# A subtraction on VectorE moved behind four additions, and two waits of GpSimd replaced by an earlier one, in the blocks of a squared-ReLU MLP

## The edit

On VectorE the subtraction `p12 - p11` moves from before the four additions 11 to 14 to behind them, just ahead of `low(7)`. On GpSimd the wait for that subtraction (`ff_sq` 8), which stood ahead of `minus(b21, b21, right_sum)`, becomes a wait for `low(6)`, and the wait for `low(7)` behind `minus` is gone. No operation is added or left out.

```diff
@@ mlp_pool, summed_block
                 high(6)
                 right_low(0, right_sum)
                 made(7)
-                pool.wait_ge(ff_sq, blk * 8 + (squares + 8))
+                pool.wait_ge(ff_lo, blk * 9 + (lows + 6))
                 minus(b21, b21, right_sum)
-                pool.wait_ge(ff_lo, blk * 9 + (lows + 7))
                 high(7)
                 right_low(1, b11)
                 high(8)
@@ mlp_dve, summed_block
                 for n in SUMS_FIRST:
                     add(7 + n, n, 0, Y_BANK[n])
                 low(6, a0[:, 1], p11, a0[:, 0])
-                dve.tensor_tensor(p12, p12, p11, ALU.subtract).then_inc(ff_sq, 1)
                 for n in SUMS_FIRST:
                     add(11 + n, 4 + n, 1, Y_BANK[n])
+                dve.tensor_tensor(p12, p12, p11, ALU.subtract).then_inc(ff_sq, 1)
                 low(7, a1[:, 1], p21, a1[:, 0])
                 for n in SUMS_FIRST:
                     add(15 + n, 4 + n, 0, X_BANK[n])
```

## The computation

```python
def _trunk(x, ...):
    for layer in range(DEPTH):                 # DEPTH = 2
        ...                                    # mixer of the layer
        x = x + mix @ w_out[layer]
        h = _rmsnorm(x, norm_ffn[layer])
        x = x + jnp.square(jax.nn.relu(h @ w_ff1[layer])) @ w_ff2[layer]
```

## The kernel as it stood

| what | value |
|---|---|
| device time, median of 3 runs | 3060.47 us |
| lowest and highest of them | 3058.41 and 3064.17 us |
| the profiled execution's own time | 3060.47 us |
| span of the profiled execution | 3058.7 us |
| TensorE matmul busy (PE) | 2898.9 us, 95% |
| VectorE busy (DVE) | 1432.0 us, 47% |
| GpSimd busy (POOL) | 1084.8 us, 35% |
| ScalarE busy (ACT) | 927.7 us, 30% |
| TensorE lines 463 and 618 in the chain that ended last | 42% and 20% of the span |
| line 950 (the subtraction that moves) | 14 times, 1.21 us each |

### Profiler output for the unedited kernel

How to read it: one execution, slowest core, us unless ns; L and a number is a source line. 1 busy time by engine, 2 the same in 40 slices (tenths; PEclk the granted TensorE clock), 3 DMA queues, 4 the chain that set the end, 5 groups by cost and what they waited for, 6 DMA issues and landing times.

```text
span 3058.7 us, 42792 instructions
## 1 busy us (share of the span) xinstructions
PE 2898.9 (95%) x17570; PEld 2688.3 (88%) x17570; DVE 1432.0 (47%) x1967; ACT 927.7 (30%) x1406; POOL 1084.8 (35%) x616
## 2 busy tenths in 40 slices
PE   5999988898999999999999999897899999999998
PEld 5999977687989889998898999886799998899987
DVE  4510226566345466545632410285445454665553
ACT  3421336453222222222223301362232222222222
POOL 1112345133134354444412132383214443544431
PEclk8999999999999999999999999999999999999999
DMA  3111230143101111011103121202400111110111
GB/s 132 42 42 60 95 115 2 56 126 130 42 14 55 55 46 36 27 55 55 62 29 111 54 92 59 107 1 83 145 28 16 53 55 55 42 35 32 55 62 62
DMA packets 120322, 185.39 MB, mean 61 GB/s; under 512 B 11333, under 2 KB 84257, under 8 KB 119428
## 3 DMA queue, kind: packets, MB, share of 16 engines
q1 hardware_dynamic: 108784, 139.97, 14.0%
q0 software_dynamic: 11280, 43.50, 4.0%
q10 hardware_dynamic: 132, 0.13, 0.0%
HBM read 150.34 MB, written 33.20 MB: 60 GB/s over the span
## 4 chain that ended last, share of the span: by engine, by line
PE 87%; DVE 5%; ACT 3%; issue 2%; POOL 1%; DMA 1%; DVEq 0%; POOLq 0%; ACTq 0%; SPq 0%
PE ps L463 42%; PE ps L618 20%; PE ps L473 13%; PE ps L698 3%; PE ps L1702 1%; DVE small L2578 1%; PE ps L1683 1%; PE ps L412 1%; PE ps L2008 1%; DVE units_r L540 0%; PE ps L2048 0%; PE ps L1668 0%; DVE spare L2839 0%; ACT spare L2447 0%; DMA units<-state_gla_s 0%
## 5 line engine op out<-in xcount | busy, mean ns | idle before, releaser
L463 PE MATMUL ps<-units_r,split 128*128 128x384 f32 x7344 | 1290.4, 336 | 10.8 <-DVEq L276 10.8
L463 PEld LDWEIGHTS ps<-units_r,split 128*128 128x128 f32 x7344 | 1285.9, 189 | 15.8 <-issue 14.5
L473 PE MATMUL ps<-split,units_r 128*128 128x256 f32 x3456 | 425.0, 285 | 20.7 <-DVE units_r L540 19.1
L473 PEld LDWEIGHTS ps<-split,units_r 128*128 128x128 f32 x3456 | 420.0, 193 | 22.3 <-issue 19.4
L858 POOL TENSOR_TENSOR split<-raw,split 128x1024 fp32r<-128x1024 f32 x98 | 268.3, 2751 | 445.8 <-ACT split L759 445.0
L256 POOL TENSOR_TENSOR split<-raw,split 128x2048 fp32r<-128x2048 f32 x44 | 203.6, 4628 | 596.4 <-ACT split L251 596.4
L924 DVE TENSOR_TENSOR units<-units,ps 128x512 f32<-128x512 f32 x434 | 282.2, 680 | 113.9 <-PE ps L618 113.9
L912 DVE TENSOR_TENSOR units<-units 128x1152 f32<-128x1152 f32 x56 | 106.7, 1906 | 450.9 <-ACT units L756 450.9
L618 PE MATMUL ps<-split,units_r 128*128 128x512 f32 x1344 | 311.9, 391 | 0.0
L618 PEld LDWEIGHTS ps<-split,units_r 128*128 128x128 f32 x1344 | 251.2, 188 | 56.3 <-DVE units L924 3.7
L618 PE MATMUL ps<-split,spare_r 128*128 128x512 f32 x1008 | 241.9, 395 | 0.0
(11 more groups left out here) (398 smaller groups left out, 3153.6 us busy)
## 6 DMA issues: line engine op xcount, KB each, us to landing
raw<-w_ff SPq DMA_DIRECT2D x64, 1024.0 KB, 5.4
raw<-w_in_even SPq DMA_DIRECT2D x14, 1024.0 KB, 5.2
raw<-w_in_odd SPq DMA_DIRECT2D x12, 1024.0 KB, 5.6
raw<-w_out SPq DMA_DIRECT2D x8, 1024.0 KB, 8.7
units<-x_prompt SPq DMA_DIRECT2D x4, 1536.0 KB, 8.7
stream<-units POOLq DMA_DIRECT2D x1, 4608.0 KB, 14.7
park_gv<-spare POOLq DMA_DIRECT2D x36, 128.0 KB, 2.1
units<-park_gv SPq DMA_DIRECT2D x3, 1536.0 KB, 10.9
```

Source lines behind the costliest of these rows:

```text
L463: last = pe.matmul(ps[:, bank + n, 0:GN], weights(slab, a, k, c0, P), h[b][:, k, n * GN:(n + 1) * GN], start=(k == 0 and q == 0), stop=(k ...
L473: last = pe.matmul(out, h[b][:, k, n * P:(n + 1) * P], weights(slab, a, k, 0, COLS), start=(k == 0 and q == 0), stop=(k == KC - 1 and q == 2))
```

## Timing with the edit

Slower: a run takes 0.9% more time than it did.

The changed kernel took 3088.19 us (median of 4 runs, 3087.86 to 3090.29) against 3061.51 us before (4 runs, 3058.41 to 3064.17): 26.7 us more, a ratio of 1.009 with a 95% interval of [1.0075, 1.0105]. The span of the profiled execution grew from 3058.7 to 3086.2 us, by 27.5 us.

What follows compares the result with a forecast made beforehand. TensorE was taken to bound the loop, so a new wait of about 2.25 us a block adds 14 x 2.25 = 31.5 us: 3060.5 + 31.5 = 3092 us, between 3080 and 3100.

Steps and rivals of the forecast that it cites:

- TensorE bounds the block, and a new wait of it is paid in full: Over one block's 94.00 us TensorE is busy for 94.00 us; any new wait is paid in full, 14 times.
- VectorE and GpSimd take turns, an instruction each, when both read SBUF alone: Working from SBUF alone they alternate: the subtraction took 3.32 us, not 1.21, and GpSimd's next 3.26 instead of 2.40.
- The subtraction can't start sooner, because the last addition ahead of it waits for TensorE's product: The last of additions 11 to 14 needs TensorE's product of about 1490.9, so VectorE reaches p12 - p11 at about 1491.6.
- TensorE waits for the addition behind low(7) and not for low(7): Addition 15, which TensorE also waits for, comes behind low(7) at 1498.2; TensorE has loaded its last weights at 1496.04.
- The size of the loss: At addition 15 TensorE stands for about 2.25 us a block, 14 x 2.25 = 31.5 us in all.

## Looking back

### Why the prediction was right in its direction and mechanism, and a little too large

The main cause of the slowdown: with GpSimd's wait for VectorE's low(7) gone, GpSimd's next low parts (`right_low`) run beside VectorE's subtraction and low(7), and each of those two is held until the GpSimd instruction then running has ended. They take 2.55 and 3.41 us instead of about 1.2 us each, the addition behind them comes late, and TensorE, whose matmuls had no idle time in the block, stands for 2.02 us there, in each of 14 blocks. It takes both halves of the change. With that one wait put back the kernel took 3067.5 us instead of 3088.2; with the subtraction alone put back ahead of the additions it took 3062.6 us.

- **TensorE bounds the block, and a new wait of it is paid in full.** Right that it bounds the block, and nearly right on the price: a wait of 2.02 us made a block 1.89 us longer, 96.16 us instead of 94.27 (the 94.00 us that the prediction called a block's length is a little short of one). 14 x 1.89 = 26.5 us is nearly the whole 26.7 us measured. GpSimd's earlier start won nothing, since TensorE had not been waiting for GpSimd.
- **VectorE and GpSimd take turns, an instruction each, when both read SBUF alone.** Right. With the subtraction moved behind low(7), the first instruction in line still took 2.55 us and the second 3.43 us, whichever operation it was; with GpSimd kept still both took 1.22 us. In the changed kernel the subtraction ended 1.09 us after the GpSimd instruction that it met, GpSimd's next 2.25 us after the subtraction, and low(7) 1.08 us after that. The additions, with one operand in PSUM, took 0.67 to 0.69 us, beside GpSimd or not. The Trainium skill, "SBUF — State Buffer", section "Who interferes with whom", says that a VectorE instruction with two SBUF inputs contends with a GpSimd instruction that reads SBUF, while one with a single SBUF input, outside the two-port modes, doesn't contend; its section "Summary: rules for kernel authors" says that the second to issue is blocked until the first is done. The trace agrees, with 2.55 and 3.41 us against 1.22 us, and 0.69 us for the additions.
- **The subtraction can't start sooner, because the last addition ahead of it waits for TensorE's product.** Right: that addition ends 1.13 us after the weight loads of the next products begin (1503.56 and 1502.43), against 1.18 us before, when the subtraction ran ahead of it. Ahead of that addition the subtraction had cost 0.05 us at most; behind it, it is on the path.
- **TensorE waits for the addition behind low(7) and not for low(7).** Right. With low(7) ahead of the subtraction it was done 1.97 us before TensorE needed it, and the kernel still took 3089.5 us.
- **The size of the loss: a wait of 2.25 us a block, 31.5 us in all.** Too large, by 5 us in the sum; here the prediction missed, in two terms. The first is the wait, which measured 2.02 us. On the clock of the kernel before, the subtraction was to end at 1494.15, low(7) at 1497.55, the addition at 1498.2 and TensorE to go on at 1498.3. Measured, with 11.94 us taken off (by so much TensorE's loads ahead of the wait lie later in the changed kernel), they are 1494.08, 1497.41, 1498.00 and 1498.06. The lengths were laid end to end, while in the trace an instruction starts up to 0.08 us before the one ahead of it on its engine ends (low(7) starts at 1505.94, the subtraction ends at 1506.02). So the addition, 0.67 us long, adds 0.59 us and not 0.65, and TensorE follows it by 0.06 us and not 0.1. The second term is the price of the wait, taken as paid in full: 0.04 us lay between these loads before too, and the 48 weight loads behind the wait reach the next group of loads in 10.79 us instead of 10.89. Why they are that much quicker no run shows. 14 x 0.23 us of the wait and 14 x 0.13 us of its price are the 5 us.

How the loss adds up: with nothing held, the addition would be done 1.58 us before TensorE's loads run out (in the run with the wait put back it began 2.25 us before that and lasts 0.67 us). The two holds are 2.55 - 1.22 = 1.33 us and 3.41 - 1.22 = 2.19 us, 3.52 us together, and 3.52 - 1.58 = 1.94 us is left over for TensorE to wait, plus 0.06 us to the next load. GpSimd left free costs nothing that can be measured where only one instruction is held ahead of the addition: with the subtraction back ahead of the four additions the time was 3062.6 us (ratio 1.0004 [0.9995, 1.0014]), although low(7) took 3.41 us there too, with 0.44 us of slack left; with the subtraction moved behind the next low part it was 3062.2 us, with 1.36 us left.

The run with the wait put back kept 6.4 us (ratio 1.002 [1.0009, 1.003]). That is a second and smaller effect: the subtraction behind the additions makes low(7) later, GpSimd waits for it, and TensorE's loads stand for 0.61 us a block until GpSimd's next low part is there. A block took 94.74 us there, 0.47 us more than before the change, and 14 x 0.47 = 6.6 us.

### What to carry to other kernels

A semaphore wait between two engines that share no data at that place may still keep them out of each other's way: before taking it out, lay both engines' next instructions side by side, let them take turns, and compare the sum of the holds with the slack of whatever the bounding engine waits for. Here 3.52 us of holds met 1.58 us of slack. Work put in the gap in which an engine waits for the bounding engine is nearly free (here the subtraction, 1.21 us long, cost 0.05 us at most); the same work put behind that wait takes from the slack of what follows, at its held length.

### What the runs showed of the hardware that was not expected

A start 0.09 us behind GpSimd's was enough for a hold of 2.2 us. With the subtraction back ahead of the additions, low(7) started at 1494.15, behind a GpSimd instruction of 2.41 us that had started at 1494.06; it ended 1.09 us after that instruction and took 3.41 us, where it took 1.22 us with GpSimd held by a semaphore. Before that run such a hold stood only as the far end of a range of 1.3 to 3.4 us. The time of the kernel didn't show it (3062.6 against 3061.1 us), because 0.44 us of slack was left.

A standstill of TensorE cost a little less than its length. In each of the 14 blocks the 48 weight loads behind the wait of 2.02 us reached the next group in 10.79 us, against 10.89 us in the kernel before.
